# Three of a decoder's four norms run per tile of 128 rows, and two sets of weights get buffers of their own

## What was changed

Norms 1 to 3 run per tile of 128 rows. POOL makes the row factors of one tile at a time (in norm 0 too), DVE scales one tile, PE turns all eight chunks of this tile into two banks (`turn_tile`), ACT takes the four blocks of the first bank out and DVE the four of the second (`tile_out`), by four 128x128 instructions each in place of one 128x512 for a chunk. The steps of different tiles are interleaved by hand. The router's weights get a tile of their own: the loads of layer 0 stand on ACT before the output product, those of layer 1 on SP behind the attention's weights. The last two pieces of w_out go to other buffers (the scan's convolution buffers and the end of the modulation buffer) and are loaded earlier. The gate row's copy moves on DVE, in the MoEs behind the routing arithmetic, at norm 2 ahead of the gathered rows. The sums of modulation pieces 10 and 11 use bank 0 instead of bank 7.

```diff
-    "n_sq": NT, "n_rs": 1, "n_xn": NT, ...
+    "n_sq": NT, "n_rs": NT, "n_xn": NT, ...
+        def wo_piece(n):
+            return wo_ssd[n % 2 + 2 * (n >= CT // 2 - 2)]
+        def tile_bank(i, tt, hh):
+            return bank[2 * tt + hh] if i == 1 else bank[4 * (tt % 2) + hh]
+        rtw = sb("rtw", [P, KD, 32])
+        rtb = sb("rtb", [P, NG + NE])
-        wo_ssd = [hT_flat[:, i * 2048:(i + 1) * 2048].rearrange("p (c n) -> p c n", c=2) for i in range(2)]
+        wo_ssd = [v.rearrange("p (c n) -> p c n", c=2) for v in
+                  (hT_flat[:, 0:2048], hT_flat[:, 2048:], work[:, conv_at:conv_at + 2048], wts[:, 3 * EXPERT_SLOT:3 * EXPERT_SLOT + 2048])]
...
# SP
-            for n in range(3, 8):
+            for n in range(3, 6):
                 sp.wait_ge(sem("pe_wo"), n - 1)
                 load_wo(n)
-                if n == 5:
-                    sp.wait_ge(sem("d_late"), 2)
-                    load_expert(0, 2, 2)
-                    load_w2(0, 2, 2)
+                if n == 3:
+                    load_wo(6)
+            sp.wait_ge(sem("d_late"), 2)
+            load_wo(7)
+            load_expert(0, 2, 2)
+            load_w2(0, 2, 2)
...
             sp.dma_start(wkv, dsa_in[:, :, OFF_K:OFF_K + 512]).then_inc(sem("wkv_in"), 16)
+            load_router(sp, 1)
             sp.wait_ge(sem("pe_qkv"), NT)
...
# PE
+            def turn_tile(i, tt):
+                pe.wait_ge(sem(f"n_xn.{i}"), count(f"n_xn.{i}", tt + 1))
+                if i > 1 and tt > 1:
+                    tile_out(i, tt - 2)
+                for hh in range(2):
+                    for k in range(4):
+                        last = pe.transpose(tile_bank(i, tt, hh)[:, k * P:(k + 1) * P], xn[:, tt, 4 * hh + k:D:KD], ident[:])
+                    last.then_inc(sem(f"n_tr.{i}"), 1)
...
# ACT, in moe(l)
-                squares(i)
-                act.wait_ge(sem(f"x_up.{i}"), count(f"x_up.{i}", NT))
-                (five starts of router loads)
+                if l == 0:
+                    square(1, 0)
+                    square(1, 1)
+                    tile_out(1, 0)
+                    tile_out(1, 1)
+                    square(1, 2)
+                    square(1, 3)
+                else:
+                    for tt in range(3):
+                        square(3, tt)
+                    tile_out(3, 0)
+                    square(3, 3)
+                    tile_out(3, 1)
+                tile_out(i, 2)
                 act.wait_ge(sem("rows_set"), 16 * (-(-OVER * P // SEQ)))
                 act.wait_ge(sem(f"n_xn.{i}"), count(f"n_xn.{i}", NT))
                 act.dma_start(xn_dram[l].rearrange("(t p) d -> p t d", p=P), xn[:]).then_inc(sem(f"xn_stored.{l}"), 16)
-                norm(i)
+                tile_out(i, 3)
...
+            load_router(act, 0)
             moe(0)
# DVE
+            def tile_out(i, tt):
+                dve.wait_ge(sem(f"n_tr.{i}"), count(f"n_tr.{i}", 2 * tt + 2))
+                for k in range(4):
+                    dve.tensor_scalar(hT[:, 4 + k, tt * P:(tt + 1) * P], tile_bank(i, tt, 1)[:, k * P:(k + 1) * P],
+                                      acol[:, i, 4 + k:5 + k], modcol[:, 3 * i, 4 + k:5 + k], ALU.mult, ALU.add)
+                dve.drain().then_inc(sem(f"n_ev0.{i}"), 1)
...
# DVE, before norm 3
+            scale_columns(3)
+            for tt in range(3):
+                scaled(3, tt)
             for hh in range(2):
                 output(NT - 1, hh)
+            tile_out(3, 0)
+            tile_out(3, 1)
+            scaled(3, 3)
+            tile_out(3, 2)
+            tile_out(3, 3)
             moe(1)
```

More of the change, by code:

```diff
@@ L989, in moe @@
                                 down_over(ob)
[L991 to L995 removed]
             moe(0)
             gate(2, (2, 3))
[L1000 removed]
+            for tt in range(NT):
+                turn_tile(2, tt)
             hT_ready(2)
@@ L1143, in _ @@
             pe.wait_ge(sem("d_xo"), 8)
+            for tt in range(NT):
+                turn_tile(3, tt)
+                if tt == 2:
+                    gate(3, (2, 3))
             moe(1)
@@ L1189, in _ @@
             act.wait_ge(sem("x_in"), 16)
-            squares(0)
-            norm(0)
+            for tt in range(NT):
+                square(0, tt)
+            act.wait_ge(sem("n_col.0"), 1)
+            for k in range(1, KD, 2):
+                act.wait_ge(sem("n_tr.0"), k + 1)
+                act.activation(hT[:, k, :], bank[k % 6][:], ACT.Identity, bias=modcol[:, 0, k:k + 1],
+                               scale=acol[:, 0, k:k + 1]).then_inc(sem("n_ev1.0"), 1)
             parts_out(1, dt_parts, bank[5])
@@ L1378, in moe @@
                                 result(NP + ob)
+            load_router(act, 0)
             moe(0)
-            squares(2)
-            norm(2)
+            for tt in range(3):
+                square(2, tt)
+            tile_out(2, 0)
+            square(2, 3)
+            for tt in range(1, NT):
+                tile_out(2, tt)
             parts_out(3, wi_parts, bank[3])
```

171 lines of the change are left out of this document (97 added, 74 removed).

## The program it belongs to

```python
for i in range(DEPTH):                               # DEPTH = 2
    mod = (cond @ ada_w[i] + ada_b[i])[:, None, :]
    shift_m, scale_m, gate_m, shift_f, scale_f, gate_f = jnp.split(mod, 6, axis=-1)
    h = rms_norm(x) * norm_mix[i] * (1.0 + scale_m) + shift_m
    y = ssd_mixer(h, ...) if i % 2 == 0 else dsa_mixer(h, ...)   # each ends in a product with w_out
    x = x + gate_m * y
    h = rms_norm(x) * norm_ffn[i] * (1.0 + scale_f) + shift_f
    x = x + gate_f * hierarchical_moe(h, w_group, b_group, w_expert, b_expert, w1, w3, w2)
# rms_norm(x) = x * rsqrt(mean(x * x, axis=-1) + 1e-6)
# hierarchical_moe routes each row: a product with w_group and w_expert (20 columns), then two experts of 16
```

## The kernel as it stood

| | before |
|---|---|
| device time, median of 3 runs | 1537.65 us (1535.99 to 1544.04) |
| the profiled execution | 1538.15 us, of which 1536.3 us are its span |
| busy share of the span | PE 80%, DVE 42%, ACT 23%, POOL 12% |
| DMA | 291.14 MB, mean 190 GB/s |
| mean granted TensorE clock | 0.89 of full speed |

### One profiled run, no edit

One profiled execution on the slowest core, in us unless ns is written; L12 is line 12 of the kernel. 1 busy time (PEld: TensorE's weight loads), 2 busy tenths in 40 slices (PEclk: granted clock), 3 DMA queues, 4 the chain that ended last, 5 costly groups with the idle time before them and its releaser, 6 DMA issues.

```text
span 1536.3 us, 14503 instructions
## 1 busy us (share of the span) xinstructions
PE 1234.1 (80%) x4659; PEld 648.7 (42%) x4659; DVE 643.7 (42%) x1338; ACT 360.4 (23%) x901; POOL 190.5 (12%) x273
## 2 busy tenths in 40 slices
PE   4899989989989589863977955978969993696891
PEld 2455655656556434332323422433444442332340
DVE  1347567567567632043221214267534323221123
ACT  1234334334334300010211102112154421111110
POOL 1003223233132310000000010000000000100002
PEclk9899999999999589985998987988979996798896
DMA  9630971641630855144899746000090009499935
GB/s 342 216 109 19 337 250 52 212 167 59 212 123 21 342 203 195 67 171 175 344 422 422 316 156 232 1 1 0 1 274 1 1 21 364 167 391 421 422 161 193
DMA packets 100520, 291.14 MB, mean 190 GB/s; under 512 B 16800, under 2 KB 49872, under 8 KB 84192
## 3 DMA queue, kind: packets, MB, share of 16 engines
q1 hardware_dynamic: 76160, 241.32, 41.8%
q10 hardware_dynamic: 18240, 26.91, 5.1%
q0 software_dynamic: 6048, 22.02, 3.9%
HBM read 270.24 MB, written 27.85 MB: 194 GB/s over the span
## 4 chain that ended last, share of the span: by engine, by line
PE 46%; issue 24%; DMA 7%; DVE 7%; POOL 4%; ACT 3%; DVEq 3%; POOLq 2%; SPq 2%; ACTq 2%
PE bank L635 38%; DMA wts<-in_moe_w 4%; DVE wts L1481 1%; DMA work<-in_ada_w 1%; POOL work L560 1%; POOLq L559 1%; SPq L395 1%; ACTq L1305 1%; DVE work L1481 1%; PE bank L890 1%; PE bank L1074 1%; POOL work L625 1%; ACT xn L1432 1%; POOL work L614 1%; DVEq L1496 1%
## 5 line engine op out<-in xcount | busy, mean ns | idle before, releaser
L635 PE MATMUL bank<-wts 128*128 128x512 f32 (+1 forms) x1280 | 471.4, 525 | 4.7 <-DVE work L1481 4.7
L635 PE MATMUL bank<-wts,work 128*64 128x512 f32 (+1 forms) x1120 | 381.0, 618 | 35.0 <-DMA wts<-in_moe_w 15.1
L635 PEld LDWEIGHTS bank<-wts 128*128 128x128 f32 x1280 | 248.0, 197 | 204.8 <-issue 186.7
L635 PEld LDWEIGHTS bank<-wts,work 128*64 128x64 f32 (+1 forms) x1120 | 147.9, 168 | 249.2 <-issue 235.4
L1153 ACT ACTIVATE work<-bank 128x512 f32<-128x512 f32 (+1 forms) x120 | 62.8, 539 | 260.9 <-PE bank L635 206.8
L1481 DVE SCALAR_TENSOR_TENSOR work<-work,bank 128x256 f32<-128x256 f32 x58 | 24.3, 420 | 224.0 <-ACT work L1334 217.3
L635 PE MATMUL bank<-work 128*64 128x512 f32 (+2 forms) x304 | 101.5, 589 | 17.3 <-DVEq L1783 15.6
L1481 DVE SCALAR_TENSOR_TENSOR work<-work 128x512 f32<-128x512 f32 (+5 forms) x129 | 99.6, 772 | 22.1 <-ACT work L1212 8.9
L1481 DVE SCALAR_TENSOR_TENSOR wts<-wts,cond 128x1024 f32<-128x1024 f32 x68 | 88.1, 1296 | 4.2
L1334 ACT ACTIVATE work<-bank 128x256 f32<-128x256 f32 x26 | 10.0, 384 | 270.3 <-PE bank L635 270.3
L663 PE MATMUL bank<-ident,xn 128*128 128x128 f32 x128 | 27.0, 374 | 53.9 <-DVE xn L1512 37.6
(11 more groups left out here) (203 smaller groups left out, 1252.9 us busy)
## 6 DMA issues: line engine op xcount, KB each, us to landing
wts<-in_moe_w SPq DMA_DIRECT2D x90, 1024.0 KB, 21.7
wts<-in_ada_w SPq DMA_DIRECT2D x10, 4096.0 KB, 13.8
work<-in_moe_w SPq DMA_DIRECT2D x24, 1024.0 KB, 21.3
wts<-in_ssd_w_in SPq DMA_DIRECT2D x16, 1024.0 KB, 10.1
slot_rows<-work ACTq DMA_DIRECT2D x26, 512.0 KB, 7.8
xn<-in_moe_w SPq DMA_DIRECT2D x12, 1024.0 KB, 21.6
wts<-in_ssd_w_in SPq DMA_DIRECT2D x16, 512.0 KB, 13.6
work<-running_sums ACTq DMA_DIRECT2D x32, 256.0 KB, 3.3
```

Source lines behind the costliest of these rows:

```text
L635: return pe.matmul(out, lhsT, rhs, start=(k == 0), stop=(k == n - 1))
```

## Measured

Change in run time: -2.4%.

The changed kernel took 1501.82 us (median of 4 runs, 1498.17 to 1503.1) beside 1540.03 us of the kernel before on the same chip (4 runs): a ratio of 0.9755, with a 95% interval of 0.9732 to 0.9779. Its profiled execution took 1503.1 us, with a span of 1501.3. The span is 35.0 us shorter than before and the median 38.2; the prediction's sum was 37.8, its number 1500 us. The same kernel, measured again later, took 1508.99 (last experiment), so that the total came within 2 us is in part luck; the stages are the test.

What follows compares the result with a forecast made beforehand. The prediction took PE's chain around the norms to bound the kernel: w_out waits, router starts on ACT, norm 2's plain row. Norm 1 with w_out 18.5, norm 3 15.8 and norm 2 3.5 sum to 37.8 us: 1500 us, range 1494 to 1513.

Steps and rivals of the forecast that it cites:

- The last w_out pieces: Ahead of norm 1: PE's 4.98 us wait for w_out goes, and tile 0's gating gets 1.8 us shorter; 6.8 us.
- Norm 1: Last gating to `narrow`: 11.2 us in place of 21.25, only tile 3 left; with 1.7 for `narrow`, 11.7 us.
- the short `narrow`: In norm 1, `narrow` takes 1.96 us as in norm 3, not 3.68: 1.7 us, bounds 0 and 1.7.
- Norm 3: Last output half to `narrow`: 9.6 us in place of 25.38, without router starts on ACT; 15.8 us.
- The bound of 12 for a lower clock: Norm 3 gains only 12 us if PE runs its transposes and gate product at the lower clock.
- Norm 2: First added expert rows to `narrow`: gains 3.5 us; 5.8 without POOL's stop, a loss of 1 if products start slow.
- The second wait that was named: Norm 2: SP starts `wiw` 3.92 us after x is complete; it lands at 942.6, almost when `hT` is full, 943.1.
- the rival at 1511: Norm 2 loses 1, norm 3 gives 12 at the lower clock, norm 1's `narrow` stays 3.68: 10 us less; chance 0.14.
- Costed at nothing: Gate row copies in the MoEs, sums of pieces 10 and 11, norm 0's finer factors, moved router loads: 0 us.
- The rival of the expert loads: Expert loads between x and routing have fixed length and take back half of norms 1 and 3: 1515; chance 0.05.
- the slower rival: Layer 0's router loads delay modulation piece 10, then w_out piece 3; 8 us free, slower than before from 46; chance 0.02.
- The rule on small tiles (1510): 128x128 takings out cost each of three norms 3.2 us, all on the path through DVE's fixed order; chance 0.08.

Runs made afterwards that it cites:

- last experiment: The changed kernel, unaltered, rerun beside one with no POOL drain in norm 2, early `wiw` and late layer 1 experts 3 and 4: 1508.99 us beside 1504.34.

## Looking back

### Why the prediction was right, and where it was not

*The last w_out pieces* (6.8): 7.04 here and 6.91 alone. The wait and the slow first tile both went as costed.

*Norm 1* (11.7 with the short `narrow`): 12.9, from 13.01 less 1.78, plus 1.70. Each step held; the row factor of one column is half a microsecond shorter than the bound that I took from four columns, and the 16 transposes cost 1.8 and not 2.3. What the prediction's first part says, that "the whole norm stands behind the starts", holds for norm 3 and is only half true for norm 1, where the run with the router's tiles alone gained 2.1: the starts and the plain row ended within 2 us of each other. The sum was not hurt, since it compared whole chains and did not add up edits. The prediction reads the earlier trace rows as a clock of 0.50 "after each pause"; its second row has 1.00, behind a wait of PE of 1.66 us, so that rival had less for it than it says.

*Norm 3* (15.8): 15.86. The bound of 12 for a lower clock was not needed ahead of `narrow`; the low clock came with it. Behind it it took 1.5 us, where I had costed nothing, but these lie inside what the expert loads cost.

*Norm 2* (3.5, bounds 5.8 and -1): 1.4 up to `narrow`, and -1.7 behind it, so -0.3. This is the term that was mis-sized. It took POOL's stop at the 1.89 us of the trace before, as a fixed price; the stop is a drain that lasts until 1.0 us behind the landing of the gathers, and the change moves the first drain ahead of that landing: the `tensor_scalar` before it stood 10.80 us behind the last gather's end, in this row of POOL, and 1.83 after.

```profile
932.60 0.20 POOL L518 TENSOR_SCALAR rstd<-ssq 128x4 f32<-128x4 f32 x1 [10.80 <-ACT xn L1160]
```

So the stop grew to 4.49 and fell between the additions. The second wait that was named, the landing of `wiw`, moved with the additions and came last. With drain and `wiw` out of the way this row gains 3.8 us against before up to `wi` (42.33 to 38.58), about what was predicted. (The bound of 5.8 without POOL's stop comes to 5.6 by its own terms, the rival at 1511 to 1510 and the one at 1515 to 1514; no range or chance hangs on this.)

*Costed at nothing.* The rival of the expert loads came true in part, and small: they took 3.3 us back from `narrow` of norm 3 to layer 1's rows, none at layer 0's gather (4.75 and 4.79), and no expert stage got longer by them. The reason given against it, that these loads end well before the gather, holds before the change and fails behind it, since the norm that they ran beside is 15.9 us shorter. The router's loads delay modulation piece 10 as the slower rival has it, by little: its first row on DVE is at 557.85 (557.69 before), where 8 us were free. The Trainium skill, DMA: Bandwidth & Descriptors, section "Issuing engines are not separate DMA queues", has transfers of different engines share the DMA engines; the trace agrees, with 14.3 us for piece 10 to land beside the router's loads (14.4 in two other profiles) instead of 13.9 (13.9 and 14.1 in two others without them there). Piece 11, started behind them, took 14.5 us, but 13.0 in the second profile of the same kernel and 13.3 before, so its 1.4 us are not theirs. The rule on small tiles (1510) did not decide: DVE had idle time between the tiles (1.33 and 2.03 us in norm 1's rows above), and norms 1 and 3 came out as costed.

Sum: 35.0 against 37.8; norm 2 lacks 3.8, the two rows behind norm 3 lack 3.3, norm 1 with w_out gives 1.5 more, and 2.8 came from the expert and attention stages, whose spread is larger than that. These 2.8 us are luck.

### What to carry to other kernels

When a wait is removed from a chain, ask what else ended within a few microseconds of it: two edits that gained 2.1 and 3.7 us alone gained 13.0 together, because each had covered the other. When work is moved forward, look at what it now comes directly behind on its engine: a drain that cost 1.89 us after some gathers had landed cost 4.49 ahead of their landing, and put this into the middle of another engine's additions. When a stage gets shorter, ask also which transfers it had hidden: two experts' loads that had ended 6.4 us ahead of a gather ended 5.0 us behind its start. Where the same code takes 193 or 198 us from one execution to the next, compare stages, not totals.

### What was not expected of the hardware

A POOL drain behind indirect transfers held POOL until 1.0 us behind the landing of the last one, in eight profiled executions, while a pow between them ran at once. The first drain behind them stopped for 1.89 us even where they had landed 4.0 us or 84 us earlier. The start of a 48 KB load in small pieces took ACT's queue 5.63 and 11.98 us, and 5.68 in the kernel with the starts put back, and nothing else ran on ACT in that time. And the granted clock differs between executions of one kernel over the same matmuls (a mean of 0.89 and of 0.83 in 50 us of an expert stage), in executions whose stage differed by 5 us; and behind one and the same wait of 2.23 us of PE it fell in one kernel and stayed in another.
